# Hybrid decoder block: value products three slots behind their scores, value weights loaded as f32 and cast by ScalarE

### Which function is being tuned?

```python
h = rmsnorm(x, norm1_g[l]) * (1.0 + sc1) + sh1          # sc1, sh1 from c_act @ w_ada
proj = h @ w_in[l]                                       # q, k, v, glu, gates
# differential attention: 4 heads, two softmaxes each over 64 channels, 128-wide values
s1 = jnp.einsum('bhqd,bhkd->bhqk', qa, k1) * scale + bias[None]
s2 = jnp.einsum('bhqd,bhkd->bhqk', qb, k2) * scale + bias[None]
p1 = jax.nn.softmax(jnp.where(causal, s1, NEG_INF), axis=-1)
p2 = jax.nn.softmax(jnp.where(causal, s2, NEG_INF), axis=-1)
w = p1 - lam * p2
a = jnp.einsum('bhqk,bhkv->bhqv', w, vh)                 # then rmsnorm, @ w_o_attn
u = causal_depthwise_conv(u_lin * jax.nn.sigmoid(u_gate), conv_w[l], conv_b[l])
cv = jax.nn.silu(layernorm(u, ...)) @ w_o_conv[l] + b_o_conv[l]
y = jax.nn.sigmoid(g_attn) * a + jax.nn.sigmoid(g_conv) * cv
x = x + gt1 * (y @ w_out[l])
x = x + gt2 * ((jax.nn.silu(fg) * fu) @ w_ffn_out[l])    # fg, fu from h2 @ w_ffn_in
return rmsnorm(x, final_g)
```

### What was edited?

The distance SK between scores and value product goes from 2 to 3, and everything that follows a chunk's end (copy, combine, squares, power, scaling, transposing store) moves back by one slot; there is one slot more at the end. The ring PT keeps four tiles. The value weights are no longer loaded by GpSimd with a cast into WIN[1]; SyncE loads them as f32 in four parts into memory that the values VA take later, between the last two WADA tiles and ahead of tile 2 of x. ScalarE casts the parts into WIN[1] between the squares of tiles 1 and 2. GpSimd sets the columns of ones in VA later, behind tile 3.

```diff
-SK = 2
+SK = 3
-NSLOT = NS + 8
+NSLOT = NS + 9
+        WVF = V(o_V, F32, 8, 512)
 # TensorE, values(t)
-                q.wait_ge(d_win[1], d_win[1].at('v'))
                 for kc in range(8):
+                    q.wait_ge(ac_wv, ac_wv.at(kc // 2))
                     I = e.matmul(bank(b), lhsT=HT[:, kc, t * 128:(t + 1) * 128], rhs=WIN[1][:, kc, :],
 # ScalarE
-            for t in range(4):
-                square1(t)
+            square1(0)
+            square1(1)
+            for i in range(4):
+                q.wait_ge(d_wv[i], d_wv[i].at())
+                e.copy(out=WIN[1][:, 2 * i:2 * i + 2, :], in_=WVF[:, 2 * i:2 * i + 2, :]).then_inc(
+                    ac_wv.sem, ac_wv.up(i))
+            square1(2)
+            square1(3)
...
-                if g - 3 in CHUNK_END:
-                    k = CHUNK_END[g - 3]
-                    q.wait_ge(pe_av, pe_av.at(g - 3))
+                if g - 4 in CHUNK_END:
+                    k = CHUNK_END[g - 4]
+                    q.wait_ge(pe_av, pe_av.at(g - 4))
...
-                if g - 4 in CHUNK_END:
-                    k = CHUNK_END[g - 4]
+                if g - 5 in CHUNK_END:
+                    k = CHUNK_END[g - 5]
...
-                if g - 7 in CHUNK_END:
-                    k = CHUNK_END[g - 7]
+                if g - 8 in CHUNK_END:
+                    k = CHUNK_END[g - 8]
 # VectorE
-                if g - 3 in CHUNK_END:
-                    combine(CHUNK_END[g - 3])
+                if g - 4 in CHUNK_END:
+                    combine(CHUNK_END[g - 4])
...
-                if g == NS + 2:
+                if g == NS + 3:
                     q.wait_ge(d_woa, d_woa.at())
 # GpSimd
-            q.wait_ge(dv_ada, dv_ada.at(8))
-            e.dma_start(out=WIN[1], in_=win3[:, :, 1024:1536]).then_inc(d_win[1].sem, d_win[1].up('v', by=16))
-            q.wait_ge(dv_c, dv_c.at())
-            e.memset(VA[:, :, :, 128:130], 1.0).then_inc(po_set.sem, po_set.up('VA'))
             for t in range(NT):
                 norm1(t)
+                if t == 3:
+                    q.wait_ge(ac_wv, ac_wv.at(3))
+                    e.memset(VA[:, :, :, 128:130], 1.0).then_inc(po_set.sem, po_set.up('VA'))
...
-                if g - 5 in CHUNK_END:
-                    attn_power(CHUNK_END[g - 5])
+                if g - 6 in CHUNK_END:
+                    attn_power(CHUNK_END[g - 6])
 # SyncE
+            def load_wv(i):
+                q.wait_ge(dv_c, dv_c.at())
+                e.dma_start(out=WVF[:, 2 * i:2 * i + 2, :], in_=win3[:, 2 * i:2 * i + 2, 1024:1536]).then_inc(
+                    d_wv[i].sem, d_wv[i].up(by=16))
             for w in range(8):
                 e.dma_start(out=WADA[w], in_=wada_d[2 * w:2 * w + 2].rearrange("a p k -> p a k")).then_inc(
                     d_wa[w].sem, d_wa[w].up(by=16))
                 if w == 5:
                     load_x(0)
                     load_x(1)
-                if w == 6:
-                    load_x(2)
-            for t in range(3, NT):
+                if w >= 6:
+                    load_wv(2 * w - 12)
+                    load_wv(2 * w - 11)
+            for t in range(2, NT):
                 load_x(t)
...
-                if g - 7 in CHUNK_END:
-                    k = CHUNK_END[g - 7]
+                if g - 8 in CHUNK_END:
+                    k = CHUNK_END[g - 8]
```

More of the change, by code:

```diff
@@ L204, in program @@
         d_win = [sig("d_win%d" % i) for i in range(2)]
+        d_wv = [sig("d_wv%d" % i) for i in range(4)]
         d_ug = [sig("d_ug%d" % i) for i in range(2)]
@@ L222, in program @@
         pe_gate, pe_wout, pe_ff1, pe_ff2 = sig("pe_gate"), sig("pe_wout"), sig("pe_ff1"), sig("pe_ff2")
-        ac_c, ac_ss, ac_ht = sig("ac_c"), sig("ac_ss"), sig("ac_ht")
+        ac_c, ac_ss, ac_ht, ac_wv = sig("ac_c"), sig("ac_ss"), sig("ac_ht"), sig("ac_wv")
         ac_lam, ac_eb, ac_glu, ac_p, ac_o = sig("ac_lam"), sig("ac_eb"), sig("ac_glu"), sig("ac_p"), sig("ac_o")
```

### Where does the old version spend its time?

How to read it: one execution, slowest core, us unless ns; L and a number is a source line. 1 busy time by engine, 2 the same in 40 slices (tenths; PEclk the granted TensorE clock), 3 DMA queues, 4 the chain that set the end, 5 groups by cost and what they waited for, 6 DMA issues and landing times.

```text
span 1060.4 us, 18972 instructions; the slowest of 8 cores (1055.2 to 1060.4 us)
## 1 busy us (share of the span) xinstructions
PE 974.0 (92%) x6375; PEld 545.7 (51%) x6452; DVE 586.5 (55%) x1044; ACT 448.5 (42%) x883; POOL 281.6 (27%) x428
## 2 busy tenths in 40 slices
PE   0199998998999899999999999999999999999996
PEld 0154554555555444444444444444888444445886
DVE  5584458456355558657787744544346443343336
ACT  0472876867786455534446111111572111111221
POOL 0241436427257710011011111110333111110123
PEclk9999999999999999999999999999999999999999
DMA  8996070520152263499684199996596687780446
GB/s 278 284 240 57 11 104 11 76 41 14 47 65 37 46 90 60 70 226 250 141 216 83 20 140 141 143 144 80 76 114 132 121 106 100 99 108 3 56 56 160
DMA packets 151408, 112.51 MB, mean 106 GB/s; under 512 B 63504, under 2 KB 136464, under 8 KB 151312
## 3 DMA queue, kind: packets, MB, share of 16 engines
q0 software_dynamic: 105264, 48.24, 38.6%
q1 hardware_dynamic: 45952, 62.78, 20.9%
q10 hardware_dynamic: 96, 0.26, 0.1%
HBM read 140.62 MB, written 8.39 MB: 141 GB/s over the span
## 4 chain that ended last, share of the span: by engine, by line
PE 79%; DMA 6%; DVE 4%; issue 4%; ACT 3%; POOL 2%; SPq 0%; DVEq 0%; POOLq 0%; ACTq 0%
PE ps L643 14%; PE ps L647 14%; PE ps L660 11%; PE ps L623 5%; PE ps L596 5%; PE ps L467 4%; PE ps L520 4%; PE ps L550 4%; PE ps L474 4%; PE ps L422 3%; PE ps L498 3%; PE ps L611 3%; DMA mem<-w_in 2%; PE ps L482 2%; PE ps L576 2%
## 5 line engine op out<-in xcount | busy, mean ns | idle before, releaser
L643 PE MATMUL ps<-mem 128*128 128x512 bf16 x691 | 165.0, 379 | 0.8
L647 PE MATMUL ps<-mem 128*128 128x512 bf16 x688 | 164.8, 379 | 0.8
L828 ACT ACTIVATE mem<-ps 128x512 f32<-128x512 f32 x88 | 52.5, 597 | 258.4 <-PE ps L643 253.8
L660 PE MATMUL ps<-mem 128*128 128x256 bf16 x1408 | 154.3, 273 | 3.9 <-DVE mem L1167 2.1
L725 ACT ACTIVATE mem<-ps 128x1024 bf16<-128x1024 f32 (+1 forms) x144 | 136.5, 975 | 44.0 <-PE ps L498 43.8
L660 PEld LDWEIGHTS ps<-mem 128*128 128x128 bf16 x1408 | 137.5, 98 | 21.1 <-issue 5.3
L1161 DVE SCALAR_TENSOR_TENSOR mem<-mem,ps 128x512 f32<-128x512 f32 x88 | 60.5, 687 | 135.5 <-ACT mem L828 135.3
L647 PEld LDWEIGHTS ps<-mem 128*128 128x128 bf16 x704 | 68.9, 98 | 83.0
L643 PEld LDWEIGHTS ps<-mem 128*128 128x128 bf16 x704 | 68.8, 98 | 82.7 <-issue 0.6
L520 PEld LDWEIGHTS ps<-mem 128*128 128x128 bf16 x1088 | 71.8, 98 | 48.6 <-issue 20.7
L520 PE MATMUL ps<-mem 128*128 128x129 bf16 x1088 | 84.9, 220 | 10.1 <-DVE mem L968 7.1
(11 more groups left out here) (123 smaller groups left out, 1325.5 us busy)
## 6 DMA issues: line engine op xcount, KB each, us to landing
mem<-w_ffn_in POOLq DMA_DIRECT2D x44, 512.0 KB, 9.1
mem<-x SPq DMA_DIRECT2D x32, 512.0 KB, 10.0
mem<-w_adaT SPq DMA_DIRECT2D x32, 512.0 KB, 6.3
mem<-w_adaT SPq DMA_DIRECT2D x8, 1024.0 KB, 17.8
mem<-w_in POOLq DMA_DIRECT2D x32, 256.0 KB, 8.2
out<-mem SPq DMA_DIRECT2D x62, 128.0 KB, 2.2
mem<-w_ffn_out POOLq DMA_DIRECT2D x16, 384.0 KB, 10.9
mem<-w_ffn_out POOLq DMA_DIRECT2D x16, 320.0 KB, 9.9
```

Of the source, the lines that this page charges most:

```text
L643: I = e.matmul(bank(ba), lhsT=w[:, kc, fi * 128:(fi + 1) * 128], rhs=H2T[:, kc, sl], start=(kc == 0), stop=(kc == 7))
L647: I = e.matmul(bank(bu), lhsT=w[:, kc, 256 + fi * 128:256 + (fi + 1) * 128], rhs=H2T[:, kc, sl], start=(kc == 0), stop=(kc == 7))
L660: I = e.matmul(bank(b)[:, 0:256], lhsT=ACTT[f][:, t * 128:(t + 1) * 128], rhs=WO[k % 2][:, f, :], start=(f == 0), stop=(f == NF - 1))
```

### How long did it take before?

| | |
|---|---|
| time, median of 3 | 1061.53 us (1060.89 to 1063.17) |
| the profiled execution: time, span of its slowest core | 1061.89 us, 1060.4 us |
| spans of the eight cores | 1055.2 to 1060.4 us |
| TensorE / VectorE / ScalarE / GpSimd busy | 92 / 55 / 42 / 27% of the span |
| TensorE, ScalarE and VectorE busy in 102 to 350 us | 230.86, 187.95, 137.85 of 248 us |
| what the DMA queues moved in 20 to 30 us, 30 to 40 us, 40 to 50 us | 342, 256, 268 GB/s |
| one exponential (line 725), mean | 975 ns |
| one copy of the sums (line 709), as it stands in the chain | 0.57 us |
| one square of x (line 675) with its accumulator read | 1.06 + 0.19 us |
| third tile of x used (line 675) / last WADA tile used (line 902) | at 37.8 us / 42.8 us |

### What was predicted before the run?

The prediction took TensorE to bound the attention, busy for 231 of 248 us, with only its waits to win. From 1061.5 us it took 3 us (attention) and 1.8 us (start), giving 1056.7 us, range 1052.5 to 1062.5 us.

### Faster or slower?

The kernel needs nearly the same time, 0.22% less.

The change makes the kernel 0.22% faster: the ratio to the kernel before is 0.9978, with a 95% interval from 0.9971 to 0.9985, some 2.3 us. The medians are 1060.5 us (22 executions) against 1062.7 us for the kernel before, measured beside it again. The ratios here leave out executions in which a die ran at a lower clock throughout; medians don't, so ratios are what is compared.

A forecast was written before the change was run, and what follows sets the result against it.

The forecast's parts named there:

- 3 us in the attention: Attention, TensorE's waits: value products get 1.33 us more each, most of a 5.3 us wait goes, 3 us counted as won.
- 1.8 us at the start: Start: tile 3 of x lands near 46 us, so the first value product starts near 49.8 us instead of 51.6 us.
- faster by over 0.2%: Whole kernel: the outcome faster by over 0.2%, given a chance of 0.64.
- Most of the 5.3 us should go: Attention: most of the 5.3 us that value products wait for VectorE's near-bias multiply should go with one slot more.
- Part of the wait moves to the scores, because the ring of four holds the odd exponentials: Attention, short chunks: odd slots' exponentials wait for a late value product, so part of the wait moves to the scores; unsized.
- The 51.6 us: Start: the time at which the first value product starts before the change, from which the prediction counted 1.8 us.

### Why was the prediction wrong?

The forecast was 1056.7 us from 1061.5 us, 4.8 us faster: 3 us in the attention, 1.8 us at the start. Measured was a gain of 2.3 us (ratio 0.9978, 0.9971 to 0.9985). The direction was right, and both terms of the sum were too large: in the mean of eight cores the attention gave 1.7 us (2.3 us where the clock stayed full) and the start 0.7 us. The outcome that was called likeliest, faster by over 0.2%, came about by a margin of 0.02%, which is luck.

**The main cause of what was measured** is in the attention: with one slot more, value products stop waiting for the near-bias multiply (7.0 us became 1.2 us), but 3.1 us of that return as a longer wait for the copy of the sums (2.3 us became 5.4 us), so the stage falls from 256.1 to 253.8 us where the clock is full. The start adds 0.7 us. The slot shift alone gave a ratio of 0.9991, the load alone 0.9989, and their product is that of the whole change within the intervals.

**"Most of the 5.3 us should go": right.** In the stretch that the prediction read, all of it went.

**"Part of the wait moves to the scores, because the ring of four holds the odd exponentials": the step that failed in the attention.** The scores wait less than before (3.4 to 2.2 us), and with six tiles in the ring the attention was only about 0.5 us shorter and the copy wait still 5.2 us. The wait moved to the copy instead, for which the prediction counted no loss. At the starts of heads 1 and 2, GpSimd's convolution sums and tap weights slow VectorE (two `combine` steps 1.70 us against 0.62 us, one near-bias multiply 2.30 us against 0.29 us). ScalarE stands in front of squares that need that `combine`, and the copy stands behind them in the same queue. With GpSimd's work moved to other slots, the copy wait fell to 2.1 us and the attention to 251.9 us; the same move in the kernel before cut the near-bias wait to 2.7 us and the attention to 252.5 us. The late value product was one symptom of a slow VectorE, and a slot more cured the symptom.

**The 3 us of attention: 2.3 us at full clock, less on some cores.** The prediction counted on an unchanged clock. The change leaves single waits of 1.8, 2.1 and 2.2 us, and on two of eight cores the granted clock dropped behind them, on one of these behind all three, to the level of 1.2 GHz (0.50 to 0.52 over 2 us); that core needed 257.6 us for the attention, more than before. The other six cores had the same waits and no drop. Repeating scores in these waits left no dip on any core, and 253.9 to 254.5 us on all, but the ratio to the kernel before was 0.9975, the same as with the change (0.9978). In the kernel before, no core had a dip. What a dip costs the slowest core in the median was not shown.

**The 1.8 us at the start: the step that failed there.** The prediction placed the landing of tile 3 of x near 46 us, which is right (46.2 us), and then summed square, scaling, transposes and eviction to 49.8 us. The eviction isn't on this path (the first value product follows the transposes of tile 3), while GpSimd's two steps, some 0.9 us, are on it and were left out. The path ended at 50.3 us on the core with that landing and at 50.8 us in the mean of all, and the kernel before also starts at 50.8 us in the mean. The 51.6 us that the gain was counted from was one of the latest of eight cores (49.6 to 52.0 us). So of the 1.8 us, 0.8 us were never there to win and 1.0 us went to the longer path: the first value product gained nothing in the mean; the load's end and tile 3's chain change places. The 0.7 us come later, between the first value product and the first scores (49.9 us before, 49.2 us after), in the first 16 value matmuls (5.6 us before, 4.9 us after). The prediction had no term for that, and its cause stays open.

### What carries over to other kernels?

When a wait names an engine, look at how long that engine's instruction took against its usual duration; if it is several times longer, find who ran beside it, since more slack for the waiter can pass the delay on to the next one in an in-order queue (here 3.1 of 5.8 us). A gain at the start is to be read on all cores, not on the slowest one. Look at the granted clock behind long waits of TensorE, on every core; filling them here brought the clock back but no time that could be measured.

### What was not expected of the hardware?

- The granted clock fell behind TensorE's waits of about 2 us, between stretches of steady work, but not on every core that had such waits: in single profiled executions on two of eight cores with the change, six with the slots alone, five with six tiles, six with the change and GpSimd's work moved, two with that move in the kernel before, none with the waits filled, none in the kernel before. One dip takes about 1.7 us of full-clock time, an estimate from one row (on core 5 of the change, 180 to 184 us at 0.57).
- A dip need not cost anything: with the load alone four cores dipped once at 172 to 180 us, behind waits of 1.3 and 1.0 us, and still took 255.9 us, as the others did; a near-bias wait of 1.3 us that followed on a core without a dip is not there on one with it.
- Moving four convolution sums of about 3.6 us each (1.27, 1.08 and 1.27 us in the median) per stage, in two stages, and some tap weights, to other slots of GpSimd was worth at least as much in the kernel before as the change itself: ratio 0.9970 against 0.9978, intervals that overlap, and 3.5 against 2.3 us of attention at full clock.
